# Opening phase reordered: x behind eight modulation units in two parts, TensorE kept busy before it, modulation sums in halves

**Profile.** One profiled execution on the slowest core, in us unless ns is written; L12 is line 12 of the kernel. 1 busy time (PEld: TensorE's weight loads), 2 busy tenths in 40 slices (PEclk: granted clock), 3 DMA queues, 4 the chain that ended last, 5 costly groups with the idle time before them and its releaser, 6 DMA issues.

```text
span 977.3 us, 18750 instructions
## 1 busy us (share of the span) xinstructions
PE 942.7 (96%) x7042; PEld 908.3 (93%) x7042; DVE 822.4 (84%) x1256; ACT 422.5 (43%) x726; POOL 63.5 (6%) x76
## 2 busy tenths in 40 slices
PE   2999999999999999999999999999999999999998
PEld 2887889999998999999999999999999989998887
DVE  5887968887999778999887999888999986879964
ACT  2220125444655444444444444444556655743331
POOL 1000000010110000132100000000011100000000
PEclk9999998999999999999999999999999999999999
DMA  9999988888876878899959555544455445587962
GB/s 366 409 399 399 379 298 319 293 329 330 325 286 233 294 260 312 322 370 377 339 176 321 193 176 189 175 151 140 164 175 193 172 163 203 199 315 288 360 227 75
DMA packets 77666, 261.26 MB, mean 267 GB/s; under 512 B 7952, under 2 KB 8592, under 8 KB 77344
## 3 DMA queue, kind: packets, MB, share of 16 engines
q1 hardware_dynamic: 72384, 240.90, 67.5%
q10 hardware_dynamic: 2880, 10.49, 2.7%
q0 software_dynamic: 2336, 8.98, 2.6%
HBM read 256.07 MB, written 4.19 MB: 266 GB/s over the span
## 4 chain that ended last, share of the span: by engine, by line
PE 72%; DVE 19%; DMA 4%; issue 2%; ACT 2%; SPq 1%; DVEq 0%; ACTq 0%
PE bank L835 13%; PE bank L836 13%; PE bank L837 13%; PE bank L856 6%; DVE wlo L1204 5%; PE bank L893 4%; PE bank L980 4%; DVE acc L1214 4%; PE bank L983 4%; PE bank L982 4%; PE bank L854 3%; DMA Y<-ada_units 3%; DVE Y L1431 2%; PE bank L927 2%; DVE acc L1234 1%
## 5 line engine op out<-in xcount | busy, mean ns | idle before, releaser
L496 ACT ACTIVATE whi<-raw 128x1024 fp32r<-128x1024 f32 x256 | 270.1, 1060 | 382.3 <-PE bank L837 217.0
L1204 DVE TENSOR_TENSOR wlo<-raw,whi 128x1024 fp32r<-128x1024 f32 x256 | 312.0, 1234 | 74.9 <-ACT whi L496 73.6
L835 PE MATMUL bank<-hhi,whi 128*128 128x256 f32 x912 | 263.8, 289 | 2.5 <-ACT T L741 0.9
L836 PE MATMUL bank<-hlo,whi 128*128 128x256 f32 x912 | 259.3, 284 | 0.0
L837 PE MATMUL bank<-hhi,wlo 128*128 128x256 f32 x912 | 259.1, 284 | 0.0
L1214 DVE SCALAR_TENSOR_TENSOR acc<-ada,cact,acc 128x1024 f32<-128x1024 f32 x144 | 187.4, 1302 | 23.9 <-DMA ada<-ada_units 12.6
L835 PEld LDWEIGHTS bank<-hhi,whi 128*128 128x128 f32 x912 | 176.2, 193 | 5.3 <-issue 3.1
L836 PEld LDWEIGHTS bank<-hlo,whi 128*128 128x128 f32 x912 | 176.2, 193 | 0.1
L837 PEld LDWEIGHTS bank<-hhi,wlo 128*128 128x128 f32 x912 | 176.1, 193 | 0.0
L980 PE MATMUL bank<-whi,hhi 128*128 128x256 f32 x512 | 146.7, 287 | 0.0
L982 PE MATMUL bank<-whi,hlo 128*128 128x256 f32 x512 | 144.9, 283 | 0.0
(11 more groups left out here) (195 smaller groups left out, 1220.2 us busy)
## 6 DMA issues: line engine op xcount, KB each, us to landing
raw<-w_slabs SPq DMA_DIRECT2D x260, 512.0 KB, 4.5
ada<-ada_units SPq DMA_DIRECT2D x160, 512.0 KB, 6.6
raw<-w_slabs ACTq DMA_DIRECT2D x20, 512.0 KB, 7.0
V<-ada_units SPq DMA_DIRECT2D x16, 512.0 KB, 9.7
Y<-ada_units SPq DMA_DIRECT2D x16, 512.0 KB, 11.3
X<-xT SPq DMA_DIRECT2D x1, 2048.0 KB, 12.6
x_dram<-X POOLq DMA_DIRECT2D x4, 512.0 KB, 8.5
outT<-X POOLq DMA_DIRECT2D x3, 512.0 KB, 4.9
```

The lines of the kernel that those rows point to most:

```text
L496: act.activation(whi[:, slot], raw[:, slot], ACT.Copy).then_inc(hi_done, 1)
L835: mm(out, whi[:, s, k, :], ahi[:, c, :], start=(c == 0), stop=False)
L836: mm(out, whi[:, s, k, :], alo[:, c, :], start=False, stop=False)
L1204: dve.tensor_tensor(wlo[:, s], source, whi[:, s].bitcast(F32), ALU.subtract)\
```

**Starting point.**

| what | value |
|---|---|
| time, median of 3 runs | 981.98 us (980.69 to 984.41) |
| span of the profiled execution | 977.3 us |
| PE busy over the span | 942.7 us, 96% |
| DVE busy over the span | 822.4 us, 84% |
| ACT busy over the span | 422.5 us, 43% |
| DMA, mean over the span | 267 GB/s, 261.26 MB |
| first matmul, first chunk, last chunk done | 18.20 us, 41.47 us, 140.33 us |

**Reference program.**

```python
c_act = jax.nn.silu(c)                                   # (1, 2048)
for l in range(2):
    mod = c_act @ ada_w[l] + ada_b[l]                    # 3 * 2048 columns: shift, scale, gate
    shift, scl, gate_res = jnp.split(mod[:, None, :], 3, axis=-1)
    h = _rms(x, norm_g[l]) * (1.0 + scl) + shift         # (256 tokens, 2048)
    z = h @ w_in[l]                                      # slabs of 128 columns
    ...
    x = x + gate_res * ((y * jax.nn.silu(g)) @ w_out[l])
```

**Modification.** x comes behind eight units instead of six, as two DMAs with a semaphore each. TensorE runs 80 matmuls whose result nobody reads before the statistics, 8 after them and 24 after the spread of the token factors; the six before the chunks 0 and 4 go. VectorE makes the roots and the token factors after unit 11 instead of after unit 15. Pieces 0 and 1 are handed over in halves as 2 and 3 are: four sums, two chunks normalized, four sums, two more; the second four of these two pieces go to bank `M` so that VectorE reads `O` while TensorE writes `M`. The additions of pieces 1 and 2 no longer have one unit ahead of the normalizing of the piece before. ScalarE issues the raw slabs 0 and 1 behind units 14 and 15 and after its copy of the token factors.

```diff
+        def sums(p, j):
+            return M if p < 2 and j >= HC // 2 else O
...
-            load_units(0, 6, None)
-            sp.dma_start(X[:], xT).then_inc(x_in, 16)
+            load_units(0, 8, None)
+            for part in range(2):
+                sp.dma_start(X[:, HC * part:HC * (part + 1), :], xT[:, HC * part:HC * (part + 1), :])\
+                  .then_inc(x_in[part], 16)
...
-            load_units(6, 2 * UNITS - 6, None)
+            load_units(8, 2 * UNITS - 8, None)
...
-            act.wait_ge(x_in, 16)
             for j in range(KC):
+                if j % HC == 0:
+                    act.wait_ge(x_in[j // HC], 16)
                 square_x(j, j)
             root(0, QT)
-            act.wait_ge(ada_in[unit_slot(12)], 16 * unit_uses(12, None))
-            load_slab(act, 0, None)
-            load_slab(act, 1, None)
             act.wait_ge(spread, 1)
             act.activation(DS[:, 0, 0:SEQ], XB[:, 0:SEQ], ACT.Copy).then_inc(r_copied, 1)
+            for w in range(2):
+                act.wait_ge(ada_in[unit_slot(14 + w)], 16 * unit_uses(14 + w, None))
+                load_slab(act, w, None)
...
-                ins = mm(O[:, j:j + 1], acc[:, p % 2, j * P:(j + 1) * P], ones[:, 0:1], start=True, stop=True)
+                ins = mm(sums(p, j)[:, j:j + 1], acc[:, p % 2, j * P:(j + 1) * P], ones[:, 0:1], start=True, stop=True)
...
             pe.wait_ge(const, 3)
+            keep_warm(80, O[:, SEQ:SEQ + P])
             for i in range(KC):
                 x_stat(i)
+            keep_warm(8, O[:, SEQ:SEQ + P])
+            spread_token(0)
+            keep_warm(24, O[:, SEQ:SEQ + P])
...
             def reduce_half(p, half):
-                pe.wait_ge(ada_done, UNITS * p + 8 * (half + 1) + 4)
-                if not half:
+                pe.wait_ge(ada_done, UNITS * p + 8 * (half + 1) + 4 if p in halved else UNITS * (p + 1) + 4)
+                if not half and p:
                     pe.wait_ge(mod_done, p)
...
                 if c % GROUP == 0 and p not in halved:
-                    reduce_piece(p)
-                    if p == 0:
-                        spread_token(0)
-                    keep_warm(6, M)
+                    reduce_half(p, 0)
+                    reduce_half(p, 1)
...
             dve.wait_ge(acc_zero, 1)
-            add_units(0, 16, None)
+            add_units(0, 12, None)
             dve.wait_ge(stat_done, KC)
             rsqrt(0, QT, M[:, 0:QT], D_MODEL)
             token_diag()
+            add_units(12, 4, None)
+            dve.wait_ge(r_copied, 1)
+            first_half(0)
+            second_half(0)
             dve.wait_ge(acc_zero, 2)
-            add_units(UNITS, 1, None)
-            dve.wait_ge(r_copied, 1)
-            whole(0)
-            add_units(UNITS + 1, 15, None)
+            add_units(UNITS, 16, None)
             dve.wait_ge(acc_zero, 3)
-            half_units(2 * UNITS, 1)
-            whole(1)
-            half_units(2 * UNITS + 1, 7)
+            first_half(1)
+            second_half(1)
+            half_units(2 * UNITS, 8)
             half_units(2 * UNITS + 8, 1)
```

More of the change, by code:

```diff
@@ L160, in build @@
                         for t in (SP, PTs))
-        par_in, x_in, pw_in = sem("par_in"), sem("x_in"), sem("pw_in")
+        par_in, pw_in = sem("par_in"), sem("pw_in")
+        x_in = [sem(f"x_in{i}") for i in range(2)]
         raw_in = [sem(f"raw_in{i}") for i in range(4)]
@@ L817, in _, with keep_warm @@
             mm = nc.tensor.matmul
-            def keep_warm(count, bank=PT):
+            def keep_warm(count, out=PT[:, 0:P]):
                 for _ in range(count):
-                    mm(bank[:, 0:P], ones[:], ident[:], start=True, stop=True)
+                    mm(out, ones[:], ident[:], start=True, stop=True)
             def slab(w, t, ahi, alo, gated_last=None, between=None):
@@ L1078, in _ @@
                 reduce_part(3, j)
-            keep_warm(6, M)
+            keep_warm(6, M[:, 0:P])
             unsplit_chunk(14)
@@ L1237, in keep_cols @@
             def keep_cols(p, c0, c1):
-                return dve.tensor_tensor(mod[:, p * HC + c0:p * HC + c1], O[:, c0:c1],
+                return dve.tensor_tensor(mod[:, p * HC + c0:p * HC + c1], sums(p, c0)[:, c0:c1],
                                          par[:, C_ADAB + p * HC + c0:C_ADAB + p * HC + c1], ALU.add)
@@ L1281, in norm_x @@
             def norm_x(layer, j):
-                if layer or j not in (8, 9, 12, 13):
+                if layer or j % GROUP >= 2:
                     dve.wait_ge(gain_ready, 4 * layer + j // GROUP + 1)
@@ L1446, in first_half @@
             def first_half(p):
-                dve.wait_ge(half_sum, (2, 3).index(p) + 1)
+                dve.wait_ge(half_sum, p + 1)
                 seq(keep_cols(p, 0, 4))
```

**Effect.** New time over old: 1.0103, so slower.

The changed kernel took 991.85 us (median of 4 runs, 988.95 to 992.24) beside 981.53 us for the kernel before on the same chip: ratio 1.0103, interval [1.0078, 1.0129]. It is slower by about 10 us. A ratio here is worked out over all the runs of the two kernels, and so can differ from the quotient of the two medians by up to 0.002.

What follows compares the result with a forecast made beforehand. It took DMA and VectorE to bound the opening, with no bytes moved by the change. A small gain at the start and about 1 us behind piece 1 summed to 0 to -2 us, put at -1: 981 us, range 976 to 986.5.

Steps and rivals of the forecast that it cites:

- The bound: In the opening: DMA and VectorE bind more than TensorE's start, so the sums of piece 1, at 62.50 us, cannot come much earlier.
- The first chunk at about 40 us: In the opening: after VectorE adds four units, 5.5 us, the first chunk starts at about 40 us instead of 41.47.
- The statistics: Ahead of the first chunk on TensorE: 64 records, which took 13.79 us, should take about 8 us once warmed.
- 31 to 34 us for the end of the statistics: In the opening: the 80 matmuls run to 23 or 26 us, so the statistics end at 31 to 34 us, before 32.
- The wait of VectorE ahead of the roots: After unit 11: VectorE waits for the statistics; it stands idle in the slower case, with the 80 matmuls lasting to 26 us.
- The strongest way to the other side: In the opening: VectorE idles, slots fill, DMA pauses; piece 1 done at 67, not 62.5 us, phase 3 us later, 985 us.
- The gain of 1 us behind piece 1: Behind piece 1: six idle matmuls, 2.77 us, go and sums are halved, against cold first chunks, about 1.7 us; gain about 1.
- 1.7: Behind piece 1: the cost in us of cold first chunks, set against the gain from idle matmuls removed and sums halved.

**Why the prediction was wrong.**

It said 981 us, 976 to 986.5, with a gain of 1 us as the likeliest case; the kernel took 991.85 us beside 981.53. In what follows a unit is 512 KB of `ada_w`, which VectorE adds up, a piece is sixteen units, whose sums over the partitions TensorE makes, and the roots are the inverse roots of the RMS norm of x. The main cause: 112 idle matmuls (matmuls whose result nobody reads, run to raise TensorE's clock), 28.6 us of TensorE (19.57 + 3.51 + 5.52), stand in its queue ahead of the first sums of the modulation. VectorE's new order, the roots ahead of units 12 to 15, adds to it. Both keep VectorE from freeing the slots of the stream of `ada_w`, and a phase that had been held at 408 GB/s ran short by 2.81 MB between 30 and 60 us, 6.9 us of transfer. With the idle matmuls taken out alone the kernel took 984.31 us beside 981.30 (ratio 1.0019) and ended this phase 8.6 us sooner; with VectorE's order put back as well it took 981.27 beside 981.30 (1.0011). With the order alone put back and the idle matmuls left in it took 987.94 beside 980.35 (1.0090 [1.0060, 1.0119]), and the new order alone, put into the kernel before, 985.03 beside 980.35 (1.0041 [1.0018, 1.0065]). The loss with the idle matmuls (interval 1.0078 to 1.0129) is clear of the one without them (0.9998 to 1.0040); what the order costs in a kernel without them is not clear of the noise, as 0.9998 to 1.0040 and 0.9993 to 1.0030 overlap.

**The bound, not contradicted.** It argued that the opening is bound by the DMA and VectorE, so that an earlier start of TensorE brings nothing. With the idle matmuls out and the order back the DMA never paused (406 GB/s from 40 to 50 us), and the kernel was still no faster than before. But its first sums started at 35.51 us, and at 32.76 in the kernel before: no run had them earlier, so that an earlier start brings nothing is not shown.

**The first chunk at about 40 us, wrong: this is the step that failed.** It came at 45.84 us, and the sums of piece 1, which were to stay at 62.50 us, came at 72.53. Four terms were off:
- The statistics (the squares of x summed per token) were put at 8 us, 0.12 us a record, the pace of a warm TensorE throughout. They took 11.40 us. The first half took 0.14 us a record, the second 0.22. The weight loads of the changed kernel (start, duration, records):

```profile
22.79 4.34 PEld L914 LDWEIGHTS bank<-ones,T 128*128 128x128 f32 x32
27.31 6.90 PEld L914 LDWEIGHTS bank<-ones,T 128*128 128x128 f32 x32 [0.18 <-ACT T L515]
```

- The 8 and the 24 idle matmuls, 3.51 and 5.52 us, were no term of the sum at all. They keep TensorE until 43.30 us, while VectorE is done with unit 15 at 41.4: the sums wait 1.9 us for them.
- Between the end of the statistics and the first chunk lie, beside the four units of 5.5 us, the roots and token factors (34.33 to 35.95, 1.6 us) and the sums and the normalizing (43.30 to 45.84, 2.5 us). With both, its own 31 to 34 us for the end of the statistics give 40.6 to 43.6 us, and not about 40.
- The wait of VectorE ahead of the roots was named only for the other side, if the 80 lasted to 26 us. They ended at 23 us and it waited 6.75 us all the same, since the statistics ended at 34.3 us. Even with the 80 out VectorE still waited 5.2 us for them. It was the normal case, not the bad one.

**The strongest way to the other side, right in its mechanism and too small.** Idle VectorE, full slots, a pause of the DMA and a late piece 1 is what happened. It put piece 1 at 67 us and the phase 3 us later, so it let 4.5 us at piece 1 shrink to 3; measured were 72.53 us, 10.0 us late, and 11.5 us at the end. The lateness grew by 1.5 us up to the first sums of piece 2 (20.42 us from 62.50 to 82.92 before, 21.87 us from 72.53 to 94.40 now), and from there to the last chunk both kernels take the same 57.4 us (82.92 to 140.33, 94.40 to 151.81), so nothing was made up.

**The gain of 1 us behind piece 1, right in its parts and mis-sized.** The six idle matmuls left out and the halved sums shorten the way from the sums of piece 1 to the next chunk from 4.38 us (62.50 to 66.88) to 3.45 (72.53 to 75.98). But TensorE had stood idle 5.70 us before those sums, its granted clock was 0.50 (1.2 GHz) from 75 to 80 us, the sums took 3.57 us instead of 1.95, and the three chunks 18.58 us instead of 16.21. With the idle matmuls out and the order back, at a granted clock of 1.00 from 60 to 80 us, the stretch up to the first sums of piece 2 took 18.18 us (65.45 to 83.63): 2.2 us less than before. The slow clock thus cost 3.7 us (21.87 against 18.18), where the prediction had put 1.7, and turned a gain of 2.2 us into a loss of 1.5.

**The clock.** The windows of the changed kernel:

```profile
25.00:30.00 5.00, 4.83 (x29) 4.66 (x29) 2.48 (x2) 2.91 (x7) 0.00 (x0) 0.70 1.03 409
30.00:35.00 5.00, 5.00 (x25) 5.00 (x25) 0.36 (x3) 1.87 (x5) 0.00 (x0) 0.50 0.89 353
```

The clock fell from full (2.4 GHz) to 0.50 (1.2 GHz) while TensorE was working through the statistics, matmuls of a single column, so 19.57 us of warming bought 2.4 us (13.79 to 11.40) and cost a start 4.7 us later (18.20 to 22.89).

**What stays open.** Beside the 6.9 us of the pause, some 2.8 of the 10.0 us at piece 1 go with 1.1 MB more that the DMA moved ahead of its last unit; which loads these were is not known. Of the timed ratios, those of the changed kernel, of the one without the 80 and of the one with the order back overlap; how the loss divides among the three blocks of idle matmuls is read from the traces alone. x behind eight units, the raw slabs issued later, the halves and the missing unit ahead were not run one by one; together they are worth nothing that can be measured (981.27 beside 981.30 us with all of them in). In that kernel's trace a loss and a gain nearly cancel: piece 1 is 2.95 us late, as TensorE waits 3.50 us for the raw slabs and runs its first four chunks in 23.19 us instead of 20.96, and the stretch behind it is 2.2 us shorter.

**What to carry to other kernels.**

Where a streamed phase has few buffers, cost a reordering by when the consumer frees the next buffer, not by when the next product starts; a wait put ahead of four additions can empty the DMA queue even if the data of those additions is there. Warming matmuls sit in an in-order queue ahead of real work: count every one of them in the sum, and let the block end before the data arrives for which it is to warm the engine. If an engine waits twice on the way to a point, taking out one wait may only move the idle time to the other (6.75 us ahead of the roots became 8.84 us ahead of the sums), so test both together.

**What the runs showed of the hardware.**

In the changed kernel the clock fell in the middle of 64 records of one-column matmuls: it was granted in full (2.4 GHz) until 27 us and at 0.50 (1.2 GHz) for the rest of them, with TensorE busy 4.83 of 5.00 us from 25 to 30 us and 5.00 of 5.00 from 30 to 35.

```profile
26.00:27.00 1.00, 0.94 (x9) 0.87 (x8) 0.90 (x2) 0.66 (x3) 0.00 (x0) 1.00 1.00 397
27.00:28.00 1.00, 0.91 (x6) 0.82 (x5) 0.58 (x1) 0.67 (x2) 0.00 (x0) 0.51 1.02 410
```

The pace fell with it, from 0.14 to 0.22 us a record. Without the 80 idle matmuls ahead, the same series did not reach the faster pace at all: 13.78 us for the 64 records, with TensorE busy 5.00 of 5.00 us from 25 to 30 us. Why the clock fell is not shown.

The granted clock in the rows can read full, before its first change, where the pace is that of half. Without the 80 idle matmuls the window from 25 to 30 us says 1.00,

```profile
25.00:30.00 5.00, 5.00 (x26) 5.00 (x25) 1.28 (x1) 2.38 (x7) 0.00 (x0) 1.00 1.03 411
```

yet those statistics ran at 13.78 us for 64 records, 0.215 us each, the pace of the second half of the changed kernel at a granted 0.50 (6.90 us for 32 records, 0.216 each). The 8 idle matmuls behind them took 3.72 us for 16 records, 0.23 each, and the 24 took 5.52 us for 48, 0.115 each, with 1.00 in the rows of both. The Trainium skill, page "TensorE: Matmul & The Clock Gate", section "Seeing it yourself", says of these clock events that they have been "observed to be unreliable" on trn2. These rows agree with it, and the pace of like matmuls is the safer witness here. The same page, section "What's actually happening", has 1.2 GHz as the default of an idle TensorE; the 0.215 us of the first matmuls of this kernel agree with it.
